# Layer norm at a kernel's end: separate products for mean and mean square, last tile pair summed apart, three filler transposes in place of six

### Which function is being tuned?

```
def layer_norm(x, g, b):
    mu = mean(x); var = mean(square(x - mu))
    return (x - mu) * rsqrt(var + 1e-5) * g + b

x = layer_norm(ALPHA * x + mix, ln1_g, ln1_b)
h = square(relu(x @ w_up + b_up))          # (256, 4096)
h = h @ w_down + b_down                    # (256, 1024)
x = layer_norm(ALPHA * x + h, ln2_g, ln2_b)
```

### Which lines change?

Three edits.

**Tiles 30 and 31.** `down` now runs for f = 0 to 29 and signals `most_ok` behind tile 29, so `z_flat` is copied from bank 1 then. A new function, `down_apart`, puts tile 30 into banks 3 and 4, in two halves of 128 columns (eight matmuls in place of four), and adds tile 31's three pieces on top. It waits for the same four semaphores in the same order.

**The statistics.** Four products one column wide in place of two products two columns wide: first the sums of both halves into bank 2 (`z_mean_ok`), then the squares of both halves into bank 5 (`z_square_ok`). VectorE makes `mean_off` = eps − mean² behind `z_mean_ok` and goes on to `scaled`. ScalarE takes sqrt(mean square + mean_off), the mean square from PSUM and `mean_off` as bias, behind both signals.

**Fillers.** Three transposes after tile 27 in place of six.

```
-WARM = {23: 3, 24: 3, 25: 3, 26: 3, 27: 6}
+WARM = {23: 3, 24: 3, 25: 3, 26: 3, 27: 3}
...
+            def down_apart():
+                w = slot(N_CHUNKS - 1)
+                pe.wait_ge(last_in[0], 16)
+                for half in range(2):
+                    for g in range(G):
+                        c = slice(half * FIRST, (half + 1) * FIRST)
+                        pe.matmul(bank[3 + half][g * OWN:(g + 1) * OWN, c], h_t[:, 1, 2, 3 * OWN:],
+                                  w[:, g * QW + c.start:g * QW + c.stop], start=True, stop=False)
+                for m, (a, c) in enumerate(LAST):
+                    pe.wait_ge(last_in[1 + m], 16)
+                    for g in range(G):
+                        first = D + G * a + g * (c - a)
+                        i = pe.matmul(bank[3 if c <= FIRST else 4][g * OWN:(g + 1) * OWN, a:c], h_t[:, 1, 3, 3 * OWN:],
+                                      w[:, first:first + c - a], start=False, stop=c == FIRST or c == QW)
+                    if c == FIRST or c == QW:
+                        i.then_inc(down_ok, 1)
...
-            act.wait_ge(neg_var_ok, 1)
-            A(dev[:, 1:2], neg_var[:, :], ACT.Sqrt, bias=eps[:, :], scale=-1.0).then_inc(y_dev_ok, 1)
+            act.wait_ge(mean_off_ok, 1)
+            act.wait_ge(z_square_ok, 1)
+            A(dev[:, 1:2], bank[5][:, 0:1], ACT.Sqrt, bias=mean_off[:, :]).then_inc(y_dev_ok, 1)
...
-            dve.wait_ge(y_mean_ok, 1)
-            V.tensor_scalar(neg_var[:, :], bank[2][:, 0:1], bank[2][:, 0:1], bank[2][:, 1:2], ALU.mult,
-                            ALU.subtract).then_inc(neg_var_ok, 1)
+            dve.wait_ge(z_mean_ok, 1)
+            V.scalar_tensor_tensor(mean_off[:, :], bank[2][:, 0:1], bank[2][:, 0:1], eps[:, :], ALU.mult,
+                                   ALU.subtract, reverse1=True).then_inc(mean_off_ok, 1)
```

### What does the profiler show before the change?

The page is one execution under the profiler, slowest core; times in us unless marked ns, Lnnn a source line. Parts: engine busy times, 40 slices in busy tenths (PEclk is TensorE's granted clock), DMA queues, the critical chain, the costliest instruction groups (busy, mean ns, idle before and its releaser), DMA issues.

```text
span 161.2 us, 2085 instructions; the slowest of 8 cores (159.3 to 161.2 us)
## 1 busy us (share of the span) xinstructions
PE 121.7 (75%) x896; PEld 64.2 (40%) x896; DVE 32.6 (20%) x92; ACT 30.1 (19%) x58; POOL 5.6 (3%) x21
## 2 busy tenths in 40 slices
PE   0009999999999899999669984668575575569981
PEld 0008868568888644466412220013221111123430
DVE  0006019940011466403320300021000000000033
ACT  3000020330399734344110010000100000000000
POOL 7000600000000000000000000000000000000000
PEclk9999999978999999999968998555955555555899
DMA  4999999999999999999999999999999999999920
GB/s 132 211 305 299 350 350 317 335 346 331 333 352 335 327 331 341 352 319 337 343 325 335 313 311 319 343 350 323 315 333 343 341 337 337 327 325 348 287 77 33
DMA packets 7649, 49.87 MB, mean 309 GB/s; under 512 B 980, under 2 KB 1364, under 8 KB 1748
## 3 DMA queue, kind: packets, MB, share of 16 engines
q1 hardware_dynamic: 7640, 49.74, 93.8%
HBM read 49.60 MB, written 0.13 MB: 308 GB/s over the span
## 4 chain that ended last, share of the span: by engine, by line
DMA 44%; PE 43%; SPq 9%; DVE 1%; issue 1%; ACT 0%
DMA ring<-w_dn_dram 20%; PE bank L256 20%; DMA ring<-w_up_dram 17%; SPq L199 9%; PE bank L322 9%; DMA xt<-xt_dram 7%; PE bank L249 3%; PE bank L302 2%; PE bank L289 2%; PE bank L369 2%; PE bank L391 1%; PE bank L417 1%; PE bank L356 1%; PE bank L336 1%; PE bank L312 0%
## 5 line engine op out<-in xcount | busy, mean ns | idle before, releaser
L256 PE MATMUL bank<-xt,ring 128*128 128x256 f32 x128 | 33.0, 423 | 11.8 <-DMA xt<-xt_dram 11.8
L417 PE MATMUL bank<-ring,decay 128*32 128x256 f32 (+2 forms) x272 | 28.7, 552 | 13.2 <-DMA ring<-w_dn_dram 13.1
L256 PEld LDWEIGHTS bank<-xt,ring 128*128 128x128 f32 x128 | 27.2, 215 | 17.7 <-DMA xt<-xt_dram 11.8
L391 PE MATMUL bank<-ring,root 128*32 128x512 f32 x128 | 19.1, 733 | 5.9 <-DMA ring<-w_up_dram 5.4
L417 PEld LDWEIGHTS bank<-ring,decay 128*32 128x32 f32 x272 | 9.1, 145 | 31.0 <-DMA ring<-w_dn_dram 22.9
L322 PE MATMUL bank<-ring,xt 128*128 128x512 f32 x32 | 14.2, 596 | 0.0
L391 PEld LDWEIGHTS bank<-ring,root 128*32 128x32 f32 x128 | 3.8, 124 | 18.9 <-DMA ring<-w_up_dram 10.7
L689 DVE COPY z_flat<-bank 128x256 f32<-128x256 f32 x1 | 0.4, 425 | 46.0 <-PE bank L417 46.0
L322 PEld LDWEIGHTS bank<-ring,xt 128*128 128x128 f32 x32 | 5.9, 191 | 7.1 <-issue 7.1
L541 ACT ACTIVATE z_sq<-z_flat 128x128 f32<-128x128 f32 x1 | 0.3, 309 | 41.5 <-DVE z_flat L693 41.5
L539 ACT COPY decay<-bank 128x512 f32<-128x512 f32 x2 | 1.2, 586 | 31.2 <-PE bank L398 31.2
(11 more groups left out here) (133 smaller groups left out, 81.7 us busy)
## 6 DMA issues: line engine op xcount, KB each, us to landing
ring<-w_up_dram SPq DMA_DIRECT2D x16, 1024.0 KB, 26.6
ring<-w_dn_dram SPq DMA_DIRECT2D x15, 1024.0 KB, 34.1
ring<-w_in_dram SPq DMA_DIRECT2D x10, 1024.0 KB, 21.8
ring<-w_out_dram SPq DMA_DIRECT2D x4, 1024.0 KB, 34.6
xt<-xt_dram SPq DMA_DIRECT2D x1, 1024.0 KB, 10.5
ring<-w_dn_dram SPq DMA_DIRECT2D x1, 512.0 KB, 32.9
prob<-gates_dram SPq DMA_DIRECT2D x1, 256.0 KB, 12.9
ring<-w_dn_dram SPq DMA_DIRECT2D x1, 256.0 KB, 30.7
```

Of the source, the lines that this page charges most:

```text
L256: i = pe.matmul(dst, w[:, j % 2, k, :], xt[:, k, :], start=k == 0, stop=k == KT - 1)
L391: i = pe.matmul(bank[4 + u][g * OWN:(g + 1) * OWN, :], x1_t[:, k % 2, (k // 2) * OWN:(k // 2 + 1) * OWN], w[:, g, :], start=k == 0, stop=k ...
L417: i = pe.matmul(dst[g * OWN:(g + 1) * OWN, a:c], h_t[:, u, b, g0 * OWN:(g0 + 1) * OWN], w[:, G * a + g * (c - a):G * a + (g + 1) * (c - a) ...
```

### How long did it take before?

| | |
|---|---|
| median of 3 runs | 161.52 us (161.4 to 162.0) |
| the profiled execution's own time | 162.97 us |
| its span, slowest core (6) | 161.2 us |
| spans of the eight cores | 159.3 to 161.2 us |
| TensorE busy, slowest core | 121.7 us (75%) |
| VectorE, ScalarE busy | 32.6 us (20%), 30.1 us (19%) |
| DMA queue, share of the 16 engines | 93.8% |
| HBM read | 49.60 MB, 308 GB/s over the span |

### Faster or slower?

New time over old: 0.9964, so close to no change.

| | before | after |
|---|---|---|
| median of 22 runs each | 161.55 us | 161.35 us |
| ratio after to before | | 0.9964, 95% interval 0.9947 to 0.9981 |
| profiled execution: own time, span | 162.97, 161.2 us | 160.79, 159.1 us |

The account below looks back on a forecast made before the run. The stream of weights was taken to bound the kernel until 156.2 us, then an unhidden tail. Statistics 0.26, tiles 0 and fillers 0 took 0.26 us off 161.52: 161.26, rounded 161.2; range 160.5 to 162.0.

Parts of the forecast that it names:

- What bounds the kernel: Whole kernel: the stream of weights sets the time until 156.2 us, then a tail that nothing hides.
- The statistics, 0.26 us: Tail behind the last weights: the reciprocal starts at 158.16 in place of 158.42, 0.26 us less.
- The queue of products 0.22 apart: Statistics products on TensorE: queued without waiting, they follow each other by 0.22 us, as seen on core 4.
- the two-wait price taken from TensorE: Square root on ScalarE: its second wait costs 0.08 us, as for TensorE's product L465.
- On every core, at full clock until the last product: Tail: all cores save the 0.26 us, and the granted clock stays full until the last product.
- Tile 30 in halves, 0: Tile 30's 16 records of 128 columns fit in the 0.63 us before the next piece: cost 0.
- Fillers, 0: After tile 27: three fillers less gain 0 where the weight stream binds, about 0.4 us on core 4.
- Rival (a): Slowest core has TensorE behind, so fewer fillers add 0.45 us to the gain: 160.8 us; chance 0.18.
- Rival (c): Clock falls in the stretch the three fillers leave, tiles 28 to 30 run at half clock: 162.4 us; chance 0.06.
- The reading behind rival (c): Core 6, from 113 us: the clock can fall to half although TensorE is never idle for long; busy 1.25 of 3 us.
- The sum, 0.26: Whole change: statistics 0.26, tiles 0 and fillers 0 make 0.26 us less; chance 0.62.

### Why was the prediction right, and where it was not?

The time, 161.35, lies 0.15 from the forecast 161.2, and no gain beyond 0.5% was forecast or found. The medians moved by 0.20 us where 0.26 was forecast. Such a small difference of medians proves no mechanism, and the agreement is in part luck; the mechanism is shown by the tail, hop by hop. Point by point:

- **What bounds the kernel**: as forecast, the stream of weights and a tail behind it, on the cores whose TensorE waits for the last pieces.
- **The statistics, 0.26 us**: 0.25 measured at full clock, from load to y. Forecast behind the last load: square root 1.66, squares' end 1.54, y 2.15. Measured 1.67, 1.57, 2.16. The queue of products 0.22 apart, taken from core 4, is what happened (loads at 154.72 and 154.94), and the two-wait price taken from TensorE, 0.08, was 0.06 on ScalarE. The products ended 0.03 later than forecast and the wait behind them was 0.02 shorter, so two small errors nearly cancel in the start of the square root.
- **On every core, at full clock until the last product**: this step failed. In the profile of the changed kernel only cores 2 and 3 ran the tail at full clock. At 0.81 the new tail is 0.13 longer (1.90 for 1.77), and with the products at half clock 0.68 (2.45 for 1.77). That the saving goes with it is not shown: the only cores with the old tail at 0.81, cores 0 and 1 of the tiles with twelve fillers, both late, took 2.21 and 2.22, where the late cores at full clock took 2.12 and 2.13. So the old tail is about 0.09 longer at 0.81, and most of the 0.25 should stay there, some 0.2 (an estimate from these differences). The level 0.81 was in none of the rows that I had.
- **Tile 30 in halves, 0**: right where TensorE waits. On core 3 the sixteen loads took 0.38 us, and the first piece of tile 31 was loaded as soon as it had come. The Trainium skill, "TensorE: Matmul & The Clock Gate", section "Back-to-back issue gap", has about 62 ns for each small matmul with hardware decode off, 1.0 us for sixteen as an estimate; the trace doesn't show that here. On late cores the edit is worth 0.17 with the old statistics and about 0.11 with the new, which I had left at zero although I named such cores.
- **Fillers, 0**: the ratio of the edit alone is 1.000, within 0.3%. Rival (a)'s late core appeared as the slowest one in the profile of this edit. Rival (c), tiles 28 to 30 at half clock, was not seen on any core with three fillers; what was seen is a fall in the products, on core 1 of the changed kernel (1.99), which was not among the slowest.
- **The reading behind rival (c)**: that in the earlier trace rows the clock fell although TensorE is never idle for long was read from the busy sum, and the timeline says otherwise. On core 6 TensorE had waited 1.94 us for weights just ahead of the fall:

```profile
116.18 1.83 PE L417 MATMUL bank<-ring,decay 128*32 128x256 f32 x16 [1.94 <-DMA ring<-w_dn_dram]
```

- **The sum, 0.26**: the ratio says 0.31 to 0.86, so the forecast lies just below the interval; against the medians, 0.20, nothing is missing. The single parts gave 0.9967, 0.9989 and 1.000; each interval holds its own forecast, and their product is 0.9956. If something is missing, 0.05 us or more, it can come from late cores (0.11 to 0.17 each time one ends last) and from fillers; how much of each is not shown, and the scatter of the runs covers it.

### What carries over to other kernels?

In a tail that nothing hides, follow signals from the last arrival and give each hop its own number; a forecast by such hops came out within 0.03 us of the trace on the path at the same clock (`scaled`, off the path, started 0.05 earlier than forecast). Let the last instruction wait for two engines side by side rather than for one behind the other, and write the wait that ends last first. And take the slowest of many cores as the case to optimize: an edit that does nothing on the typical core (a copy moved forward) can shorten the tail of the one that is late.

### What was not expected of the hardware?

```profile
91.00:97.00 6.00, 6.00 (x48) 1.72 (x44) 1.38 (x2) 0.58 (x1) 0.00 (x0) 0.81 0.97 285
```

```profile
91.00:97.00 6.00, 3.66 (x32) 0.83 (x24) 0.00 (x0) 0.59 (x1) 0.00 (x0) 1.00 1.03 304
```

The square root on ScalarE started 0.10 us behind the later of its two waits, and 0.05 behind it with the late one written first. A VectorE instruction with one wait, L699, started 0.04 behind its signal.
